# Gate products from a high and a low rounded part, in spaced groups, with the sample tokens selected last

**Trace summary.** One profiled execution on the slowest core, in us unless ns is written; L12 is line 12 of the kernel. 1 busy time (PEld: TensorE's weight loads), 2 busy tenths in 40 slices (PEclk: granted clock), 3 DMA queues, 4 the chain that ended last, 5 costly groups with the idle time before them and its releaser, 6 DMA issues.

```text
span 3984.4 us, 60373 instructions
## 1 busy us (share of the span) xinstructions
PE 3415.2 (86%) x23179; PEld 2613.5 (66%) x23179; DVE 2435.9 (61%) x4890; ACT 1206.3 (30%) x2124; POOL 1559.1 (39%) x1308
## 2 busy tenths in 40 slices
PE   5989977887986666777999999999979999989997
PEld 3888836777665664455677777777756666666665
DVE  4743342230787776775587887878747676664345
ACT  3422212232431112213223523535532222222222
POOL 0221100023236662453454554454525555554530
PEclk8999985888998996788999999999989999999998
DMA  5211151324247564757999999999999999999992
GB/s 210 69 60 50 47 219 53 130 78 139 74 120 256 175 193 152 266 197 279 322 342 331 358 356 323 377 326 373 333 344 379 393 395 376 384 391 387 387 346 80
DMA packets 383630, 1002.92 MB, mean 252 GB/s; under 512 B 37129, under 2 KB 135377, under 8 KB 375664
## 3 DMA queue, kind: packets, MB, share of 16 engines
q0 software_dynamic: 150912, 549.52, 37.6%
q1 hardware_dynamic: 232432, 449.49, 31.8%
HBM read 892.33 MB, written 106.55 MB: 251 GB/s over the span
## 4 chain that ended last, share of the span: by engine, by line
PE 36%; DMA 8%; DVE 5%; ACT 2%; issue 1%; SPq 1%; POOL 0%; DVEq 0%; ACTq 0%
PE hid_ps L3377 19%; PE kept_ps L3707 7%; DMA v_raw<-in_v 6%; PE ff_ps L2582 5%; PE score_ps L3707 3%; PE gates_ps L3387 2%; DVE u_rows L2525 1%; ACT first L3421 1%; DVE dl L3774 1%; DVE first L3449 1%; DMA hidden_back<-hidden_saved 1%; DMA qt<-query_saved 1%; DMA v_rows<-in_v,idx_v 1%; DVE w_low L3780 0%; DVE acc L3787 0%
## 5 line engine op out<-in xcount | busy, mean ns | idle before, releaser
L2487 POOL DMA_INDIRECT u_rows<-in_u_rows,idx_u x512 | 657.8, 1285 | 852.3 <-DVE dots L2525 773.5
L2498 POOL DMA_INDIRECT v_rows<-in_v,idx_v x512 | 567.4, 1108 | 416.4 <-PE ff_ps L2582 204.1
L2525 DVE CUSTOM_DVE_ANT_0 u_rows<-u_rows,x_rows 128x1024 f32<-128x1024 f32 x384 | 475.9, 1252 | 29.9 <-DVE acc L3787 10.2
L3377 PE MATMUL hid_ps<-dh,u_high 128*128 128x512 f32 x1152 | 464.2, 403 | 5.2 <-DVE u_low L3460 5.2
L3377 PE MATMUL hid_ps<-dl,u_high 128*128 128x512 f32 x1152 | 462.8, 402 | 0.0
L3377 PE MATMUL hid_ps<-dh,u_low 128*128 128x512 f32 x1152 | 461.5, 401 | 0.0
L3652 ACT ACTIVATE dh<-v_raw 128x1024 fp32r<-128x1024 f32 x128 | 135.8, 1061 | 597.1 <-DMA v_raw<-in_v 384.4
L3707 PE MATMUL kept_ps<-w_high,dh 128*128 128x512 f32 x768 | 313.9, 409 | 0.0
L3707 PE MATMUL kept_ps<-w_high,dl 128*128 128x512 f32 x768 | 306.7, 399 | 0.0
L3707 PE MATMUL kept_ps<-w_low,dh 128*128 128x512 f32 x768 | 305.1, 397 | 0.0
L3460 DVE TENSOR_TENSOR u_low<-u_raw,u_high 128x1024 fp32r<-128x1024 f32 x144 | 176.4, 1225 | 160.0 <-ACT u_high L3402 154.8
(11 more groups left out here) (611 smaller groups left out, 7507.4 us busy)
## 6 DMA issues: line engine op xcount, KB each, us to landing
u_raw<-in_u SPq DMA_DIRECT2D x128, 512.0 KB, 6.6
v_raw<-in_v SPq DMA_DIRECT2D x128, 512.0 KB, 8.4
hidden_saved<-hid SPq DMA_DIRECT2D x128, 256.0 KB, 6.2
gates_saved<-gates SPq DMA_DIRECT2D x32, 1024.0 KB, 7.3
hidden_back<-hidden_saved SPq DMA_DIRECT2D x128, 256.0 KB, 10.3
g_back<-gates_saved SPq DMA_DIRECT2D x64, 320.0 KB, 12.0
slab_late<-in_w_ada SPq DMA_DIRECT2D x16, 1024.0 KB, 7.4
g_back<-gates_saved SPq DMA_DIRECT2D x32, 384.0 KB, 16.3
```

The costliest lines, as they stand in the source:

```text
L2487: self.nc.gpsimd.indirect_dma_start(self.u[:, n % RU], None, self.io["u_rows"], bass.IndirectOffsetOnAxis(ap=index, axis=axis)).then_inc(l ...
L2498: self.nc.gpsimd.indirect_dma_start(self.v[:, n % RV], None, self.io["v"], bass.IndirectOffsetOnAxis(ap=index, axis=0)).then_inc(self.v_la ...
L2525: V.tensor_tensor_reduce(self.u[:, n % RU], self.u[:, n % RU], self.rows(i), 1.0, 0.0, ALU.mult, ALU.add, accum_out=self.dots[:, i % 2, k: ...
L3377: mm = nc.tensor.matmul(ps[b % 2][:], u[:, b % RING, k], h[:, k], start=at == 0, stop=at == 3 * KD - 1)
```

**Starting point.**

| | us |
|---|---|
| median of 3 runs | 3993.56 |
| lowest and highest run | 3986.15, 4000.41 |
| span of the profiled execution | 3984.4 |
| TensorE busy in it | 3415.2 (86%) |
| VectorE busy | 2435.9 (61%) |
| ScalarE busy | 1206.3 (30%) |
| GpSimd busy | 1559.1 (39%) |
| first and last start of a matmul of the hidden layer (`hid_ps`) | 1819.5, 2958.8 |
| first and last start of a gate product (`gates_ps`) | 2172.8, 2923.0 |

**Task.**

```python
q = (xb @ peer_wq).reshape(tokens, 8, 2, 128)
s1 = einsum('bhd,kd->bhk', q[:, :, 0], sub_keys[0])     # 128 keys each
s2 = einsum('bhd,kd->bhk', q[:, :, 1], sub_keys[1])
v1, i1 = top_k(s1, 16)
v2, i2 = top_k(s2, 16)
sc, ci = top_k(v1[..., :, None] + v2[..., None, :], 16)
e1, e2 = i1[ci // 16], i2[ci % 16]
idx  = e1 * 128 + e2                                    # 8 heads x 16 experts per token
gate = softmax(sc)
act  = gelu(einsum('bkd,bd->bk', peer_u[idx], xb))
out  = einsum('bk,bkd->bd', gate * act, peer_v[idx])
```

**Patch.** Each gate is rounded into a high part and the remainder into a low part (`gate_high`, and a subtraction in place into `slots`). ScalarE scales the one-hot matrix twice, into `first_low` (one buffer) and `first`, and TensorE adds two rounded products where it formed one plain product. The sample tokens (S, 4) are selected after the last dense tile. The groups are no longer emitted in a row: they queue up once a tile is turned, and the plan takes one group at most every 3.9 us, before a selection step and after a dot.

```diff
 SELECT = [Kind(m, k == "S", i) for m, (k, i) in enumerate(
-    [("S", 0), ("S", 1), ("S", 2), ("S", 3), ("D", 0), ("S", 4), ("D", 1), ("D", 2), ("D", 3)])]
+    [("S", 0), ("S", 1), ("S", 2), ("S", 3), ("D", 0), ("D", 1), ("D", 2), ("D", 3), ("S", 4)])]
...
+GATES_APART = 3.9
...
-    out, groups = [], []
+    out = []
     for kind in SELECT:
         for step in range(STEPS):
             out.append(("select", kind.m, step))
             if step == FINISH_STEP and kind.m:
                 out.append(("finish", kind.m - 1))
-            if step == GROUP_STEP:
-                out.extend(groups)
-                groups = []
-        if not kind.sparse:
-            groups = gate_groups(kind.i)
-    return out + [("finish", NSEL - 1), ("wait", 4.0)] + groups
+    return out + [("finish", NSEL - 1)]
...
+                if not SELECT[e[1]].sparse:
+                    self.gates.extend(gate_groups(SELECT[e[1]].i))
...
+    def gate_group(self, now, out):
+
+        if not self.gates or now < self.gates_at:
+            return 0.0, 0.0
+        self.gates_at = now + GATES_APART
+        summed = 0
+        while self.gates:
+            out.append(self.gates.pop(0))
+            summed += out[-1][0] == "sum_gates"
+            if self.gates and self.gates[0][0] == "gates":
+                break
+        return 1.45, 0.7 * summed
...
         cost = feed.dots(now, out)
+        if not cost:
+            cost, long = feed.gate_group(now, out)
+            pe += long
         if not cost and feed.main:
...
-                if e[0] == "sum_gates":
-                    pe += 1.1
-        now += cost or (0.25 if not feed.main or waits else 0.0)
+        now += cost or 0.25
...
-        first = sb(ph, "first", [P, 2, GRP, NKEY])
-        second = sb(ph, "second", [P, 2, GRP, NKEY])
+        first = sb(ph, "first", [P, 2, GRP, NKEY], F32R)
+        first_low = nc.alloc_sbuf_tensor_at("first_low", [P, GRP, NKEY], F32R, offset=spare_at + 4 * 512)
+        gate_high = nc.alloc_sbuf_tensor_at("gate_high", [P, 2, P], F32R, offset=spare_at + 4 * (512 + GRP * NKEY))
+        second = sb(ph, "second", [P, 2, GRP, NKEY], F32R)
...
-                        pe.wait_ge(first_ready, GRP * (g + 1))
+                        pe.wait_ge(first_ready, 2 * GRP * (g + 1))
...
-                            mm = nc.tensor.matmul(g_ps[g % 2][:, t], second[:, g % 2, t], first[:, g % 2, t],
-                                                  start=True, stop=True)
+                            nc.tensor.matmul(g_ps[g % 2][:, t], second[:, g % 2, t], first[:, g % 2, t], start=True, stop=False)
+                            mm = nc.tensor.matmul(g_ps[g % 2][:, t], second[:, g % 2, t], first_low[:, t], start=False, stop=True)
...
+                        S.activation(gate_high[:, kind.i % 2], flat_ps[:, 2 * P:3 * P], ACT.Copy).then_inc(gate_split, 1)
...
                         act.wait_ge(first_even, g + 1)
+                        if g % NGRP == 0:
+                            act.wait_ge(gate_low, d + 1)
+                        if g:
+                            act.wait_ge(g_summed, g)
                         for t in range(GRP):
                             at = g % NGRP * GRP + t
-                            S.activation(first[:, g % 2, t], first[:, g % 2, t], ACT.Copy,
-                                         scale=slots[:, g // NGRP % 2, 2, at:at + 1]).then_inc(first_ready, 1)
+                            S.activation(first_low[:, t], first[:, g % 2, t].bitcast(F32), ACT.Copy,
+                                         scale=slots[:, d % 2, 2, at:at + 1]).then_inc(first_ready, 1)
+                        for t in range(GRP):
+                            at = g % NGRP * GRP + t
+                            S.activation(first[:, g % 2, t], first[:, g % 2, t].bitcast(F32), ACT.Copy,
+                                         scale=gate_high[:, d % 2, at:at + 1].bitcast(F32)).then_inc(first_ready, 1)
...
+                            dve.wait_ge(gate_split, d + 1)
+                            V.tensor_tensor(slots[:, d % 2, 2], slots[:, d % 2, 2], gate_high[:, d % 2].bitcast(F32), ALU.subtract)\
+                                .then_inc(gate_low, 1)
```

More of the change, by code:

```diff
@@ L150, in kernel_program @@
         env["spare_at"] = -(-spare_at // 32) * 32
-        assert env["spare_at"] + 4 * 512 <= nc.sbuf_base
+        assert env["spare_at"] + 4 * (512 + GRP * NKEY + 2 * P) <= nc.sbuf_base
         sb(top, "dense_room", [P, 2 * KD * TDN])
@@ L2685, in __init__ @@
         self.values = False
+        self.gates_at = 0.0
+        self.gates = []
     def u_tile(self, n):
@@ L2717, in take @@
             self.flush(now, out, {("exp", e[1])})
-        elif e[0] == "gates":
-            d = next(k.m for k in SELECT if not k.sparse and k.i == e[1] // NGRP)
-            self.flush(now, out, {("turn", d), ("turned", d)})
         out.append(e)
@@ L2744, in take @@
             return 1.6
-        return 1.45 if e[0] == "gates" else 0.0
+        return 0.0
+    def gate_group(self, now, out):
[9 more added lines that the diff above has]
+        return 1.45, 0.7 * summed
     def issue(self, now, out):
@@ L2933, in plan_up @@
     out += [("split_u", 0), ("low_u", 0), ("load_u", 2), ("split_u", 1), ("low_u", 1)]
-    while feed.main or piece < BEATS * PIECES or any(e[0] in ("exp", "turn", "turned") for _, _, e in feed.later):
+    while feed.main or feed.gates or piece < BEATS * PIECES or any(e[0] in ("exp", "turn", "turned") for _, _, e in feed.later):
         now += feed.weights(now, out)
@@ L3278, in take, with peer_up @@
         self.dve.sem_inc(self.s_taken, 1)
-def peer_up(nc, io, sb, pb, sems, consts, dh, dl, sparse, feed, ahead, start, select, **_):
+def peer_up(nc, io, sb, pb, sems, consts, dh, dl, sparse, feed, ahead, start, select, spare_at, **_):
     order = plan_up(feed)
@@ L3297, in peer_up @@
         flat_ps = select.flat_ps
-        (u_high, u_low, summed, finished, h0, h1, first_even, first_ready, second_ready, g_summed, g_taken, g0_stored, g1_stored) = sems(
+        (u_high, u_low, summed, finished, h0, h1, first_even, first_ready, second_ready, gate_split, gate_low, g_summed, g_taken, g0_stored, g1_stored) = sems(
             ph, "u_high_ready", "u_low_ready", "hid_summed", "hid_finished", "hid0_stored", "hid1_stored",
-            "first_even", "first_ready", "second_ready", "gates_summed", "gates_taken", "gates0_stored", "gates1_stored")
+            "first_even", "first_ready", "second_ready", "gate_split", "gate_low", "gates_summed", "gates_taken", "gates0_stored", "gates1_stored")
         u_loaded, h_stored, g_stored = start.u_loaded, (h0, h1), (g0_stored, g1_stored)
@@ L3417, in _ @@
                         g = e[1]
+                        d = g // NGRP
                         act.wait_ge(first_even, g + 1)
+                        if g % NGRP == 0:
+                            act.wait_ge(gate_low, d + 1)
+                        if g:
+                            act.wait_ge(g_summed, g)
                         for t in range(GRP):
                             at = g % NGRP * GRP + t
-                            S.activation(first[:, g % 2, t], first[:, g % 2, t], ACT.Copy,
-                                         scale=slots[:, g // NGRP % 2, 2, at:at + 1]).then_inc(first_ready, 1)
+                            S.activation(first_low[:, t], first[:, g % 2, t].bitcast(F32), ACT.Copy,
[4 more added lines that the diff above has]
+                                         scale=gate_high[:, d % 2, at:at + 1].bitcast(F32)).then_inc(first_ready, 1)
                     elif e[0] == "take_gates":
```

**Effect.** The edit cost 1.1% of the run time.

The changed kernel takes 4041.79 us (median of 4 runs, 4035.6 to 4049.39) against 3996.98 us before (median of the three runs listed ahead and a fourth): a ratio of 1.0114, 95% interval 1.0092 to 1.0136. It is slower by some 45 us, where 26 us less were forecast.

What follows compares the result with a forecast made beforehand. The prediction took TensorE to bound the hidden-layer stage. Its terms, 38 + 20 - 12 - 20 = 26 us saved, gave 3968 us, range 3930 to 4010.

Steps and rivals of the forecast that it cites:

- TensorE bounds the stage: Hidden-layer stage, about 1820 to 2965 us: TensorE is the bound, busy 92 to 100% of most 100 us stretches.
- A narrow rounded matmul saves 38 us over 128 groups: Gate products on TensorE: eight rounded 128-column matmuls take 0.75 us a group instead of about 1.05 us, saving 38 us.
- Spacing the groups wins back 20 us: Hidden stage: spacing the groups recovers part of TensorE's idle time and its waits ahead of gate products, perhaps 20 us.
- Scaling twice, with one low buffer, costs 12 us through delayed splits of the weights: ScalarE, hidden stage: about 164 us of added scalings fit on average, but bursts delay the weight splits, costing 12 us.
- About 20 us come back in the last stage, for row gathers handed over to it: Last stage: a hidden stage ending 46 us earlier hands over about 20 row gathers, so about 20 us are lost again.
- The rival: Gate groups: ScalarE stalls cost 0.5 us each, narrow matmuls gain nothing; 64 us lost, 20 regained, some 4035 us; slower 0.25.

**Why the prediction was wrong.**

The main cause of the measured 45 us: forming the gate product from two rounded parts cost 76 us, and the new order of the work (groups spaced apart, samples selected last) gave back 34 us. With the new order and the plain product the kernel took 3965.4 us against 3999.5 us before; with the rounded products 4041.8 us. (The kernel before had medians of 3997.0 and 3999.5 us in the two sessions, so 76 less 34 is not quite 45.) The 76 us have two parts that act together: a wait and more work. The low matrix has one buffer, so ScalarE, which works in order, stood still (164 us in 87 places) until TensorE had finished the product of the group before. With that wait taken away and all scalings kept, the kernel took 3989.3 us, 53 us less. With the wait kept and the second set of scalings taken away it took 4005.2 us, 37 us less. A second low buffer, which would keep the gates whole, was not tried.

- **TensorE bounds the stage: right, until the change took it away.** With the plain product in the new order TensorE was busy for 99 to 100% of each 100 us from 2200 to 2900 us, and the kernel was faster for it. With the rounded products it was busy for 93 to 98% there, and for 47.8 of the 111 us behind the last beat.
- **A narrow rounded matmul saves 38 us over 128 groups: wrong.** The price was interpolated between a quarter of a 512-column matmul and no gain. It was no gain: a group held TensorE for 0.84 us after and 0.81 us before, some 4 us more over 128 groups. The 1.05 us that the prediction set as today's price is the length of eight records that overlap; from the first to the next matmul it is 0.81 us. By the Trainium skill, "FP8 and Floating Point Precision", section "TensorE Precision Notes", a true FP32 product takes four passes through the array, and "FP32 reduced precision" reads the four-byte value and truncates it. An estimate from that page, with one pass for each reduced product, would halve TensorE's work here; these groups of 128 columns show no such gain (0.84 against 0.81 us).
- **Spacing the groups wins back 20 us: right in direction, and too small.** Spacing and the samples' new place together gained 34 us, with 17 groups still left behind the last beat. The two were not tried apart.
- **Scaling twice, with one low buffer, costs 12 us through delayed splits of the weights: this is the step that failed most, in its size and in its path.** It looked at ScalarE's mean load (30 to 56% busy) and found room. The price was 76 us, and it did not come through the splits: TensorE waited for split weights 5.4 us, as before (5.2 us). It waited at the gate products themselves, 88.5 us for a scaled matrix (36.8 us before) and 70.7 us for a result to be copied out (23.8 us before). ScalarE's wait inside its own stream, which a busy share does not show, makes up 40 to 53 of the 76 us. Half of the 76 us lay between the beats (38 us longer) and half behind the last one (37 us longer). There the last groups ran as a ring, a chain of waits that closes on itself, at 5.1 us a turn: scale, copy, multiply, scale again, with TensorE down to its slower clock. Without the wait a turn took 2.8 us.
- **About 20 us come back in the last stage, for row gathers handed over to it: did not occur.** The last stage took 1000.2 us against 1002.0 us. The hidden stage did not end sooner: from its first beat to the last stage it took 49 us more. With the plain product it took 26 us less, and the last stage still took 1000.9 us. The last stage holds 124 gathers of `peer_u` rows and 255 of `peer_v` rows for the prompt in all three, so none was handed over. Only with the beats spread as well did some time come back there: the hidden stage was 37 us shorter and the last one 12 us longer, with the same gathers and a late load of finished outputs, for which TensorE waited 21.8 us.
- **The rival.** The prediction's slower case, stalls of 0.5 us a group and narrow matmuls that gain nothing, was put at some 4035 us (its terms add up to 4038 us). The measured 4041.8 us come close to it, in part by luck: its loss of 64 us was 76 us (0.6 us a group over 128 groups), and the 20 us that it regained were 34 us. Slower had a chance of 0.25, while the wait could be read from the diff: `g_summed >= g` on one buffer, ahead of the scalings and of the copy behind them. That narrow matmuls gain nothing could not be read there.

At first sight the two traces say something else. The 88 us between the last beat and the last stage look like the whole loss, and as if 17 groups left over were its cause. With the beats spread so that none was left over, the kernel took 4032.9 us, 9 us less: most of the lost time had moved in between the beats, and the last stage was 17 us longer. In the old order, where no group is left over either, the rounded products took 4304.5 us.

The Trainium skill, "TensorE: Matmul & The Clock Gate", section "Architectural detail: the array is 16× 32×32, not 1× 128×128", says that ScalarE's queue is strict first in, first out. The trace agrees: while ScalarE stood still for 2.18 us until 2993.74 us, waiting to write the low matrix of one group, the copy of a group whose last matmul had begun at 2988.12 us stood behind it, and was made at 2996.09 us.

**What to carry to other kernels.**

When a change adds a buffer with one slot, look for the ring that it closes (here ScalarE's scaling, the copy behind it, TensorE's product, ScalarE's next scaling) and price one turn by the sum of the durations in it; an engine that is 60% busy on average can still set the pace if it works in order and waits inside its own stream. A large gap in a trace tells where the time surfaced; before calling it the cause, move it and see whether the total moves with it. A long wait is not its own price either: take it away alone, and the work beside it alone. Where a product is to get cheaper by another number format, take the price at the width in use, from one start to the next: at 128 columns there was nothing to save.

**What the runs showed of the hardware.**

- Rounded 128-column matmuls with a fresh 128x128 stationary matrix each followed one another every 0.11 us (eight of them from 2566.61 us in the kernel after, up to the next matmul at 2567.45 us), where 512-column ones took 0.23 us (2506.18 to 2506.41 us in the kernel before): a quarter of the columns at about half the price. What sets the 0.11 us was not tried.
- In the ring behind the last beat, TensorE stood still for 3.17 us between groups and its records came 0.21 us apart instead of 0.11 us: the lower of its two clocks, 1.2 in place of 2.4 GHz (mean granted clock 0.56 from 2924 to 3035 us, 0.99 in the beats before). Eight matmuls took 1.94 us from the first start to the last end, and 1.00 us between the beats. So the ring slowed the engine that it waited for, by about 0.9 us a turn.
